# Reordering the stick-breaking attention stage: logarithms ahead of the exponential, score phases one slot later

**Trace summary.** One profiled execution on the slowest core, in us unless ns is written; L12 is line 12 of the kernel. 1 busy time (PEld: TensorE's weight loads), 2 busy tenths in 40 slices (PEclk: granted clock), 3 DMA queues, 4 the chain that ended last, 5 costly groups with the idle time before them and its releaser, 6 DMA issues. The chain is left out here.

```text
span 4106.3 us, 50237 instructions
## 1 busy us (share of the span) xinstructions
PE 3936.2 (96%) x20613; PEld 3442.2 (84%) x20613; DVE 2504.9 (61%) x3730; ACT 1528.2 (37%) x2114; POOL 586.9 (14%) x421
## 2 busy tenths in 40 slices
PE   8999998998999999999999999799999999799998
PEld 7778897788999999999998886688888887578887
DVE  6432677699878875777775534575444442575443
ACT  3222225323667663333342225443222223543322
POOL 1000202101232432434321100110001110001000
PEclk9999999999999999999999999999999999899999
DMA  3344025325788888999964443142233444142322
GB/s 131 110 138 156 22 60 169 134 85 175 265 292 292 308 321 330 346 349 348 343 257 136 133 139 116 57 138 93 94 102 103 134 138 148 40 144 98 103 93 82
DMA packets 269024, 689.72 MB, mean 168 GB/s; under 512 B 19155, under 2 KB 52307, under 8 KB 251900
## 3 DMA queue, kind: packets, MB, share of 16 engines
q1 hardware_dynamic: 222716, 527.11, 37.2%
q0 software_dynamic: 36864, 134.23, 9.4%
q10 hardware_dynamic: 9216, 25.17, 1.5%
HBM read 585.50 MB, written 100.96 MB: 167 GB/s over the span
## 5 line engine op out<-in xcount | busy, mean ns | idle before, releaser
L1282 ACT CAST pe_w_high<-pe_w_raw 128x2048 fp32r<-128x2048 f32 (+1 forms) x168 | 316.4, 1883 | 531.6 <-DMA pe_w_raw<-in_peer_v_units 250.4
L1374 DVE TENSOR_TENSOR pe_w_low<-pe_w_raw,pe_w_high 128x2048 fp32r<-128x2048 f32 (+1 forms) x168 | 382.1, 2274 | 180.0 <-ACT pe_w_high L1282 179.1
L1169 PE MATMUL ps<-xn_p_high,pe_w_high 128*128 128x384 f32 (+1 forms) x1088 | 382.2, 351 | 30.9 <-DVE pe_w_low L1374 17.3
L2299 ACT CAST tail_w_high<-tail_w_raw 128x2048 fp32r<-128x2048 f32 (+3 forms) x124 | 221.4, 1790 | 442.2 <-DMA tail_w_raw<-in_w_in 144.0
L2308 DVE TENSOR_TENSOR tail_w_low<-tail_w_raw,tail_w_high 128x2048 fp32r<-128x2048 f32 (+3 forms) x124 | 266.4, 2153 | 182.7 <-ACT tail_w_high L2299 182.4
L1169 PE MATMUL ps<-xn_p_high,pe_w_low 128*128 128x384 f32 (+1 forms) x1088 | 372.6, 342 | 0.0
L1169 PE MATMUL ps<-xn_p_low,pe_w_high 128*128 128x384 f32 (+1 forms) x1088 | 372.3, 342 | 0.0
L1199 PE MATMUL ps<-pe_far_hidden_high,pe_w_high 128*128 128x384 f32 x1024 | 344.9, 337 | 12.8 <-DVE pe_near_hl L1500 8.0
L1199 PE MATMUL ps<-pe_near_hl,pe_w_high 128*128 128x384 f32 x1024 | 343.3, 335 | 0.0
L1199 PE MATMUL ps<-pe_far_hidden_high,pe_w_low 128*128 128x384 f32 x1024 | 343.3, 335 | 0.0
L1587 POOL DMA_INDIRECT home_pe_row<-in_peer_u,pe_expert x128 | 175.8, 1373 | 577.4 <-DVE pe_act L1560 381.6
(11 more groups left out here) (647 smaller groups left out, 9308.1 us busy)
## 6 DMA issues: line engine op xcount, KB each, us to landing
pe_w_raw<-in_peer_u_units SPq DMA_DIRECT2D x64, 1024.0 KB, 6.6
pe_w_raw<-in_peer_v_units SPq DMA_DIRECT2D x64, 1024.0 KB, 7.6
in_w_raw<-in_w_in SPq DMA_DIRECT2D x34, 1024.0 KB, 5.7
tail_w_raw<-in_w_up SPq DMA_DIRECT2D x32, 1024.0 KB, 5.4
tail_w_raw<-in_w_down SPq DMA_DIRECT2D x32, 1024.0 KB, 5.0
pe_w_raw<-in_w_in SPq DMA_DIRECT2D x28, 1024.0 KB, 5.1
tail_w_raw<-in_w_in SPq DMA_DIRECT2D x28, 1024.0 KB, 5.1
dram_peer_hidden<-pe_rings_r ACTq DMA_DIRECT2D x64, 384.0 KB, 5.9
```

Source lines behind the costliest of these rows:

```text
L1169: last = pe.matmul(ps[:, q, 0:n], w[:, s, at], xp[:, 4 * i + c, 0:n], start=(i == 0 and c == 0 and p == 0), stop=(i == 1 and c == 3 and p ...
L1282: act.copy(ring.flat(hi, u), ring.flat(raw, u)).then_inc(w_hi, 1)
L1374: dve.tensor_tensor(ring.flat(lo, u), ring.flat(raw, u), ring.flat(hi, u).bitcast(F32), ALU.subtract).then_inc(w_lo, 1)
L2299: act.copy(hi, raw).then_inc(self.w_hi, 1)
```

**Old kernel.**

- time, median of 3 runs: 4110.63 us (4108.06 to 4115.81)
- the profiled execution: 4108.08 us, span 4106.3 us
- TensorE busy: 3936.2 us, 96% of the span
- VectorE busy: 2504.9 us, 61%
- ScalarE busy: 1528.2 us, 37%
- mean granted TensorE clock: 0.984 of full speed
- the stage in layer 2: first score copy to last `raised`: starts 3519.78 and 3597.43 us
- the stage in layer 1: the same two: starts 2544.10 and 2621.81 us

**Task.**

```python
z = jnp.einsum('bqhd,bkhd->bhqk', q[:, start:end], k[:, :end]).astype(jnp.float32) * scale
...
before = s_idx < t_idx
log_not = jnp.where(before, jax.nn.log_sigmoid(-z), 0.0)
between = lax.cumsum(log_not, axis=3, reverse=True) - log_not
a = jnp.where(before, jnp.exp(jax.nn.log_sigmoid(z) + between), 0.0)
outs.append(jnp.einsum('bhqk,bkhd->bqhd', a.astype(v.dtype), v[:, :end]))
```

**Change tried.** The lists of three engines change; no instruction is added or taken away.

- ScalarE: `log1p(h + 2)` stands ahead of `raised(h)`, where it stood behind it.
- VectorE: `softplus(h + 1)` stands ahead of both parts of `arguments(h)` for every head; before, `softplus` of the next odd head's successor stood between score copies. The third of the first three score copies moves ahead of the remainders of the earlier stage.
- TensorE and VectorE: of the six score phases that were made before the first sums, the sixth now follows the first part of head 0's sums, and the later ones come one slot later each.

```diff
+    FIRST = 2 * F - 1
+    AHEAD = {(0, 0): FIRST, **{(2 * p + (f + 1) // 2, (f + 1) % 2): F * (p + 2) + f for p in range(PAIRS - 2) for f in range(F)}}
...
-                for s in range(F, 2 * F):
+                for s in range(F, FIRST):
                     scores(s)
                 pe.wait_ge(turn.lo_done, 4)
                 k.occupy(pe, 7, 1)
                 for p in range(PAIRS):
-                    ahead = iter(range(F * (p + 2), min(F * (p + 3), F * PAIRS)))
                     for h in (2 * p, 2 * p + 1):
                         for i in range(2):
                             suffix_sums(h, i)
-                            s = next(ahead, None)
-                            if s is not None:
-                                scores(s)
+                            if (h, i) in AHEAD:
+                                scores(AHEAD[h, i])
...
-                keep(0)
-                keep(1)
+                for s in range(F):
+                    keep(s)
                 turn.remainders(dve, (0, 1))
-                keep(2)
                 turn.remainders(dve, (2, 3))
                 softplus(0)
-                for s in range(F, 2 * F):
+                for s in range(F, FIRST):
                     keep(s)
-                for p in range(PAIRS):
-                    h, s = 2 * p, F * (p + 2)
-                    more = s < F * PAIRS
-                    softplus(h + 1)
-                    arguments(h, 0)
-                    if more:
-                        keep(s)
-                    arguments(h, 1)
-                    if h + 2 < SBH:
-                        softplus(h + 2)
-                    if more:
-                        keep(s + 1)
-                    arguments(h + 1, 0)
-                    if more:
-                        keep(s + 2)
-                    arguments(h + 1, 1)
+                for h in range(SBH):
+                    if h + 1 < SBH:
+                        softplus(h + 1)
+                    for i in range(2):
+                        arguments(h, i)
+                        if (h, i) in AHEAD:
+                            keep(AHEAD[h, i])
...
                 for p in range(PAIRS):
+                    if p + 1 < PAIRS:
+                        log1p(2 * p + 2)
                     raised(2 * p)
-                    if 2 * p + 2 < SBH:
-                        log1p(2 * p + 2)
+                    if p + 1 < PAIRS:
+                        log1p(2 * p + 3)
                     if p >= 1:
                         kept(p - 1)
                     raised(2 * p + 1)
-                    if 2 * p + 3 < SBH:
-                        log1p(2 * p + 3)
```

**Outcome.** Change in run time: -1.3%.

The kernel takes 4058.63 us, median of 4 runs (4051.97 to 4060.34), beside 4110.63 us for the kernel before, median of 3 runs; a fourth run of it, at 5732.17 us, lies apart from all the others and is left out. The ratio is 0.9868 with a 95% interval of 0.9849 to 0.9888, that is 46 to 62 us less.

A forecast was written before the change was run, and what follows sets the result against it. The prediction took a ring through ScalarE and VectorE as the bound, not any engine's work. Some 20 us over four pairs, less a tenth, gave 18 us a layer, 36 for both: 4075 us, range 4063 to 4092.

The forecast's parts named there:

- a ring through ScalarE and VectorE: Both layers' stage: exponential, next logarithms, cast, remainder and arguments take turns; the change cuts this, 18 us a layer.
- the first pair: Start of the stage: gains as much as other pairs, about 5.5 us, by its sixth score phase moving behind the first sums.
- the second: Pair with score phases: TensorE's 13.48 us in place of 19, about 5.5 us a pair.
- the third: Pair without score phases: about 10 us of TensorE or ScalarE in place of 16.
- some 20 us: Gain over the four pairs of a layer's stage, from about 5.5 us a pair, before the deduction for new waits.
- the last pair: End of the stage: it has no logarithms to hide; no separate size given.
- a tenth off: Deduction for new waits: exponential behind 2.5 to 3.8 us of logarithms, odd head's cast behind sums; leaves 18 us a layer.
- The floor of a pair with score phases: Once the change is made, such a pair takes its busiest engine's time, TensorE's 13.48 us, in place of 19.
- The strongest way to the other side: ScalarE's list blocks at logarithms awaiting scores; each exponential 2.5 us late, sixteen heads add 40 us, 4150 us; slower 0.03.
- the clock: Rival named with the experiments, not in the prediction: TensorE's higher granted clock brought the gain; no chance given.

**Why the prediction was right in kind and short in size.**

**The cause, as forecast: a ring through ScalarE and VectorE, opened by ScalarE's order.** Before, the exponential of a head was followed by the logarithms of the head after next, these by the cast, the remainder and the next head's arguments, and those released the next exponential. Over the stage no engine was full: in layer 2 TensorE was busy 55.4 of 77.65 us, VectorE 42.0, ScalarE 38.8. Each waited for the one before it. With the logarithms ahead of the exponential they need only a remainder made earlier. With that order alone the two stages lost 42.0 of the 50.6 us, and the kernel went from 4108.22 to 4069.13 us. With everything but that order they lost 17.6 us, and the kernel took 4095.71 us. The two parts overlap: the moved score phases and copies add 8.6 us in the two stages on top of the new order.

**The size was the step that failed.** The forecast took 18 us a layer, 36 in all; 24.5 and 26.0 us were measured, and 4058.63 us lies 4.4 us below the range. Its terms were 5.5 us for the first pair, 5.5 for the second (the other pair with score phases), 6 for the third, and "some 20 us" for all four, which leaves some 3 us for the last pair; then a tenth off. Cut at the exponentials of heads 1, 3 and 5, the stretches of layer 2 gained 7.4, 7.3, 6.0 and 5.4 us, those of layer 1 7.3, 7.1, 6.0 and 4.1. The third was sized rightly; the other three were too small.

- *The last pair.* It was said to have no logarithms to hide. It had: in the old order the logarithms and the cast of head 7 stood between the exponentials of heads 5 and 6, one more turn of the ring, as these rows of the kernel before show (L1982 exp, L1992 cast, L1996 the ending exponential):

```profile
3584.48 1.27 ACT L1996 ACTIVATE sb_z<-sb_z 128x1280 f32<-128x1280 f32 x1 [2.76 <-DVE sb_z L1937]
3585.66 1.25 ACT L1982 ACTIVATE sb_u<-sb_z 128x1280 f32<-128x1280 f32 x1
...
3588.32 1.26 ACT L1992 CAST sb_hi<-sb_u 128x1280 fp32r<-128x1280 f32 x1
3592.60 1.27 ACT L1996 ACTIVATE sb_z<-sb_z 128x1280 f32<-128x1280 f32 x1 [3.02 <-DVE sb_z L1937]
```

After, the same two exponentials start 1.98 us apart in place of 8.12:

```profile
3541.81 1.27 ACT L1986 ACTIVATE sb_z<-sb_z 128x1280 f32<-128x1280 f32 x1
3543.79 1.27 ACT L1986 ACTIVATE sb_z<-sb_z 128x1280 f32<-128x1280 f32 x1 [0.72 <-DVE sb_z L1937]
```

From head 6 to head 7 the distance grew a little, from 4.83 to 5.57 us.

- *The floor of a pair with score phases.* It was taken as TensorE's busy time in the old trace, 13.48 us. That was time at a granted clock of 0.86. Between the exponentials of heads 1 and 3 TensorE was busy 13.27 of 18.79 us before, with 81 matmul rows, and 11.49 of 11.49 us after, with 82 rows and at 1.00: 7.3 us gained, not 5.5. With the phases moved but the old order kept it was busy 11.75 us at 1.00, with 83 rows. A busy time read at a lower clock is no lower bound for the same work at the higher one. The row of the kernel before:

```profile
3549.95:3568.74 18.79, 13.27 (x81) 9.85 (x81) 9.79 (x13) 9.76 (x9) 2.30 (x1) 0.86 0.00 0
```

- *The first pair.* Its 5.5 us were to come from the sixth score phase, moved behind the first sums. That part was well sized: with the phases and copies alone this stretch of layer 2, to head 1's exponential, lost 5.4 us (30.17 to 24.79; 6.7 in layer 1). Left out was the first turn of the ring: with ScalarE's order alone the stretch lost 3.8 us, and the exponentials of heads 0 and 1 stood 5.59 us apart in place of 9.48. With both it lost 7.4 us (30.17 to 22.80).

The tenth taken off for new waits was not the error. ScalarE stood 4.28 us for the sixth phase's copy in layer 2 (5.66 in layer 1) and 1.75 us for sums. With the phases moved and the old order kept, head 0's exponential started 16.24 us after the first copy; with the new order it started after 17.79 us (in layer 1, 16.25 and 19.17). So the new wait cost 1.6 and 2.9 us there, near the 2 us allowed for it, and the gains above are what was left after that.

**The strongest way to the other side came only at the start.** It had each exponential late by its logarithms' 2.5 us. The first one was late, by the 1.6 and 2.9 us above. Behind it the distances between the exponentials shrank as far as head 6: they do start behind logarithms, but a pair's exponentials are needed only by the product with v, which stands behind the next head's sums, and the arguments of the next head no longer wait for them. The product of heads 4 and 5 waited 0.70 us for head 5's exponential.

**Was it the clock?** Over layer 2's stage the granted clock rose from 0.82 to 0.97. For the most part that follows from the order and does not make the gain by itself. With extra matmuls in the old order the clock of the second half rose from 0.72 to 0.93, and the sums of head 6 ended 1.9 us sooner after head 5's exponential, yet head 6's came no sooner and the stage stayed at 77.8 us. With the score phases moved and the old order kept, TensorE ran the pair with score phases at 1.00, and the pair still took 16.67 us, against 11.49 with the new order. Only once the ring was open did TensorE's time count there, and then its shorter matmuls gave about 1.8 us (13.27 to 11.49 us, an estimate from the two busy times). In one place the old kernel's clock cost time by itself: in layer 2 the product of heads 4 and 5 ran at a granted clock of 0.56 and took 4.16 us, head 7's sums started only as it ended, and the distance from head 6 to head 7 was 4.83 us; in layer 1 the product took 2.37 us, at 1.00, and the distance was 3.54. That is why the last pair gained 5.4 us in layer 2 and 4.1 in layer 1. How the clock's share divides over the first pair was not separated.

**What to carry to other kernels.**

When no engine is full and two of them wait for each other in turn, look in each in-order list for work that stands behind something it does not need, and move it ahead. Count the turns of the ring in the trace, the first and the last too, before you add up the gain: here the turns between heads 0 and 1 and between heads 5 and 6 were left out. Price the opened stage by its busiest engine at the clock that the engine will then have, not by its busy time at a lower one. Where run times spread by as much as the effect, compare the distance between two instructions of the changed stage: here unchanged stretches in the middle of the stage repeated to 0.02 us, while the first stretch of unchanged code read between 20.69 and 22.03 us, so such a distance too is read in more than one place.

**What the runs showed of the hardware that was not expected.**

In these traces TensorE's granted clock followed its own idle gaps, and it rose without any useful work. In the old order TensorE idled 5.52 us before the sums of head 4, and these took 5.31 us at a granted clock of 0.52, the lower of the two levels (1.2 GHz); with extra matmuls ahead of them the same sums took 3.28 us at 1.00, the higher one. The Trainium skill, "TensorE: Matmul & The Clock Gate", Part 1, says that "the default state is throttled, and activity releases the throttle"; these runs agree, and add that in a stage held by other engines the released clock bought no time over the whole stage (77.65 us before, 77.84 us with the extra matmuls).

An engine that is busy the whole time need not be the limit. Between the exponentials of heads 5 and 6 in the old order TensorE was busy 8.12 of 8.12 us in layer 2, at a granted clock of 0.50; in layer 1 it was busy 6.82 of 8.13 us, at 0.80. The distance was the same, because the ring through the other two engines set it.
